# First feed-forward step by token block: stationary tokens, block 0 first, and one weight piece split earlier

### What is the reference?

```python
x = x + token_mixer(rmsnorm(x, ln1_g[0]), ...)      # ends in "merged @ w_out"
h = rmsnorm(x, ln2_g[0])                            # (256, 1024)
x = x + (silu(h @ w_gate) * (h @ w_up)) @ w_down    # w_gate, w_up (1024, 2816), w_down (2816, 1024)
```

### Which lines change?

Step 0 runs as four passes with tokens stationary and weights moving: block 0 gate, block 0 up, block 1 gate, block 1 up. The transposes of block 1 stand between the first and the second pass. The eight filler matmuls ahead of these transposes become three, and the four behind them go. Each block's hidden values come out with tokens on the partitions, so TensorE transposes them (four transposes), between the gate and the up product of step 1. The fourth weight piece is split ahead of the last two copies of the transposed tokens on ScalarE and ahead of the matching subtractions on VectorE. The first turn of the loop (steps 1 and 2) is written out on TensorE.

```diff
+        FIRST_BANK = [(3, 1), (0, 2)]
...
-                norm_transposed(2 * l + 1, (1, 2, 3))
+                norm_transposed(2 * l + 1, (1,))
+                until(base + MIX_PIECES + H - 2)
+                norm_transposed(2 * l + 1, (2, 3))
...
-                    until(q0 + 2 + H)
-                    act.wait_ge(piece_used, q0 + 2)
-                    nc.scalar.activation(sg[:, :], bank[0][:, :], ACT.Silu).then_inc(sg_done, 1)
-                    until(q0 + 4 + H)
-                    act.wait_ge(hf_done, 1)
-                    nc.scalar.copy(fh_hi[:, 0, :, :], hf[:, 0, :].rearrange("p (k t) -> p k t", k=2)).then_inc(fh_h, 1)
+                    for t in range(TB):
+                        if t == 0:
+                            act.wait_ge(first_gate, 1)
+                        else:
+                            act.wait_ge(piece_used, q0 + 2)
+                        nc.scalar.activation(halves(sg[:, 256 * t:256 * t + 256].unsqueeze(1)),
+                                             unturned(bank[FIRST_BANK[t][0]][:, 0:256]), ACT.Silu).then_inc(first_sg, 1)
+                        until(q0 + 2 * t + 2 + H)
+                    act.wait_ge(first_turned, 1)
+                    nc.scalar.copy(by_block(fh_hi[:, 0, :, :]),
+                                   bank[3][:, :].rearrange("p (k t a) -> p k t a", k=2, t=TB)).then_inc(fh_h, 1)
...
                 scaled(n, 3)
+                until(base + MIX_PIECES + H - 2)
                 turned_low(n, 2)
...
                 transposes(2 * l + 1, 0, 1)
-                keep_warm(8, bank[UNIT_BANK["wo0"]])
-                transposes(2 * l + 1, 1, 0)
-                transposes(2 * l + 1, 1, 1)
-                keep_warm(4, bank[UNIT_BANK["wo0"]])
+                if l:
+                    keep_warm(8, bank[UNIT_BANK["wo0"]])
+                    transposes(2 * l + 1, 1, 0)
+                    transposes(2 * l + 1, 1, 1)
+                    keep_warm(4, bank[UNIT_BANK["wo0"]])
+                else:
+                    keep_warm(3, bank[UNIT_BANK["wo2"]])
...
+                    def first_pass(t, u):
+
+                        for half in range(2):
+                            pe.wait_ge(tl_done, 4 + 2 * t + half + 1)
+                            w = pair(piece(q0 + 2 * u + half), lambda a: a.rearrange("p (k n) -> p k n", k=4))
+                            for k in range(4):
+                                kk = 4 * half + k
+                                ins = mm3(bank[FIRST_BANK[t][u]][:, 0:256],
+                                          (xt_hi[:, kk, t * P:(t + 1) * P], xt_lo[:, kk, t * P:(t + 1) * P]),
+                                          pair(w, lambda a: turns(a[:, k, :])), kk == 0, kk == KT - 1)
+                            if t == TB - 1:
+                                ins.then_inc(piece_used, 1)
+                        if t == 0:
+                            ins.then_inc((first_gate, first_up)[u], 1)
+                        pe.wait_ge(lo_done, q0 + 2 * u + 2)
...
-                    up(q0, (None,) * 4, None, ready=4)
+                    def first_hidden_turned():
+
+                        pe.wait_ge(first_hf, TB)
+                        for k in range(2):
+                            for t in range(TB):
+                                ins = nc.tensor.transpose(bank[3][:, (2 * k + t) * P:(2 * k + t + 1) * P],
+                                                          hf[:, 0, 256 * t + k * P:256 * t + (k + 1) * P], ident)
+                        ins.then_inc(first_turned, 1)
+
+                    first_pass(0, 0)
+                    transposes(1, 1, 0)
+                    transposes(1, 1, 1)
+                    first_pass(0, 1)
+                    first_pass(1, 0)
+                    first_pass(1, 1)
...
-                    with pe.Fori(0, (STEPS - 1) // 2) as r:
+                    q = q0 + 4
+                    pe.wait_ge(first_sg, TB)
+                    up(q, (None,) * 4, None, first_hidden_turned)
+                    down(q + 4, 0, (None, None), 1)
+                    q = q0 + 10
+                    up(q, (None,) * 4, 2)
+                    down(q + 4, 1, (None, None), 2)
+                    with pe.Fori(1, (STEPS - 1) // 2) as r:
```

More of the change, by code:

```diff
@@ L322, in trunk @@
             "ya_made", "ya_h", "ya_l", "yt_h", "yt_l", "mg_made", "mg_h", "mg_l"))
+        first_gate, first_up, first_sg, first_hf, first_turned = (sem(n) for n in (
+            "first_gate", "first_up", "first_sg", "first_hf", "first_turned"))
         sg_done, hf_done, fh_h, fh_l = (sem(n) for n in ("sg_done", "hf_done", "fh_h", "fh_l"))
@@ L346, in unturned, with by_block @@
             return ap.rearrange("p (m a b) -> p m b a", m=blocks, b=2)
+        def by_block(ap):
+            return ap.rearrange("p k (a b) -> p k b a", b=TB)
+        FIRST_BANK = [(3, 1), (0, 2)]
         def own(ap, t):
@@ L1061, in _ @@
                     q0 = FFN_BASE
-                    until(q0 + 4 + H)
-                    hidden(1, 0, q0 + 4)
+                    for t in range(TB):
+                        dve.wait_ge(first_sg, t + 1)
+                        if t == 0:
+                            dve.wait_ge(first_up, 1)
+                        else:
+                            dve.wait_ge(piece_used, q0 + 4)
+                        cols = slice(256 * t, 256 * t + 256)
+                        nc.vector.tensor_tensor(halves(hf[:, 0:1, cols]), halves(sg[:, cols].unsqueeze(1)),
+                                                unturned(bank[FIRST_BANK[t][1]][:, 0:256]), ALU.mult).then_inc(first_hf, 1)
+                        until(q0 + 2 * t + 2 + H)
+                    dve.wait_ge(first_hf, TB)
+                    dve.wait_ge(fh_h, 1)
+                    nc.vector.tensor_tensor(by_block(fh_lo[:, 0, :, :]),
+                                            bank[3][:, :].rearrange("p (k t a) -> p k t a", k=2, t=TB),
+                                            by_block(fh_hi[:, 0, :, :].bitcast(F32)), ALU.subtract).then_inc(fh_l, 1)
+                    dve.sem_inc(sg_done, 1)
+                    dve.sem_inc(hf_done, 1)
                     with dve.Fori(0, (STEPS - 1) // 2) as r:
@@ L1710, in _, with up @@
                 transposes(2 * l + 1, 0, 1)
-                keep_warm(8, bank[UNIT_BANK["wo0"]])
-                transposes(2 * l + 1, 1, 0)
-                transposes(2 * l + 1, 1, 1)
-                keep_warm(4, bank[UNIT_BANK["wo0"]])
+                if l:
[3 more added lines that the diff above has]
+                    keep_warm(4, bank[UNIT_BANK["wo0"]])
+                else:
+                    keep_warm(3, bank[UNIT_BANK["wo2"]])
                 if l == 0:
                     q0 = FFN_BASE
-                    def up(q, counts, free, ready=None):
+                    def first_pass(t, u):
[9 more added lines that the diff above has]
+                                ins.then_inc(piece_used, 1)
+                        if t == 0:
+                            ins.then_inc((first_gate, first_up)[u], 1)
+                        pe.wait_ge(lo_done, q0 + 2 * u + 2)
+                    def up(q, counts, free, between=None):
                         if free is not None:
                             pe.wait_ge(sg_done, free)
-                        channels(bank[0], q, counts=counts[0:2], ready=ready)
+                        channels(bank[0], q, counts=counts[0:2])
+                        if between is not None:
+                            between()
                         if free is not None:
```

### Where does the old version spend its time?

One profiled execution on the slowest core, in us unless ns is written; L12 is line 12 of the kernel. 1 busy time (PEld: TensorE's weight loads), 2 busy tenths in 40 slices (PEclk: granted clock), 3 DMA queues, 4 the chain that ended last, 5 costly groups with the idle time before them and its releaser, 6 DMA issues.

```text
span 1433.7 us, 35214 instructions
## 1 busy us (share of the span) xinstructions
PE 1411.7 (98%) x16271; PEld 890.3 (62%) x16271; DVE 438.5 (31%) x719; ACT 303.6 (21%) x426; POOL 135.2 (9%) x164
## 2 busy tenths in 40 slices
PE   9999999999999999999999999999999999999996
PEld 7999999999999984344344344344344344344344
DVE  5775765555776563110110110110110110110122
ACT  5554454444646431000000000000000000000001
POOL 2650000000363000000000000000000000000000
PEclk9999999999999999999999999999999999999999
DMA  9755555666366455999999999999999999999993
GB/s 318 254 177 177 177 167 191 200 214 202 125 208 204 170 194 219 417 420 418 410 420 413 413 421 410 413 420 410 415 419 408 414 421 407 416 420 410 420 421 159
DMA packets 136220, 462.72 MB, mean 323 GB/s; under 512 B 8515, under 2 KB 74849, under 8 KB 121746
## 3 DMA queue, kind: packets, MB, share of 16 engines
q1 hardware_dynamic: 130498, 449.94, 80.8%
q0 software_dynamic: 2448, 7.90, 1.5%
q10 hardware_dynamic: 3136, 2.75, 0.6%
HBM read 455.70 MB, written 4.86 MB: 321 GB/s over the span
## 4 chain that ended last, share of the span: by engine, by line
PE 96%; DVE 2%; issue 1%; DMA 1%; ACT 0%; SPq 0%; POOLq 0%; DVEq 0%; POOL 0%
PE bank L1425 94%; PE bank L1575 1%; DMA mem<-in_w_in_dram 1%; PE bank L1455 0%; DVE w_lo L740 0%; DVE mem L788 0%; DVE mem L782 0%; ACT mem L537 0%; DVE mem L1006 0%; DVE x L804 0%; PE bank L1669 0%; PE bank L1543 0%; PE bank L1606 0%; DVE xt_lo L795 0%; DVE x L1212 0%
## 5 line engine op out<-in xcount | busy, mean ns | idle before, releaser
L1425 PE MATMUL bank<-mem 128*32 128x448 f32 (+2 forms) x11632 | 876.0, 463 | 0.9 <-DVE mem L1219 0.6
L1425 PEld LDWEIGHTS bank<-mem 128*32 128x32 f32 (+1 forms) x11632 | 381.0, 110 | 495.1 <-issue 377.3
L740 DVE TENSOR_TENSOR w_lo<-mem,w_hi 128x1024 fp32r<-128x1024 f32 x178 | 223.1, 1270 | 127.4 <-ACT w_hi L514 126.5
L1265 DVE TENSOR_TENSOR mem<-mem,bank 128x448 f32<-128x448 f32 x48 | 26.9, 616 | 726.1 <-PE bank L1425 726.1
L1425 PE MATMUL bank<-xt_hi,w_hi 128*128 128x256 f32 x864 | 238.8, 276 | 0.0
L1425 PE MATMUL bank<-xt_hi,w_lo 128*128 128x256 f32 x864 | 237.6, 275 | 0.0
L1425 PE MATMUL bank<-xt_lo,w_hi 128*128 128x256 f32 x864 | 237.6, 275 | 0.0
L514 ACT CAST w_hi<-mem 128x1024 fp32r<-128x1024 f32 x178 | 184.4, 1048 | 173.3 <-PE bank L1425 167.9
L1425 PEld LDWEIGHTS bank<-xt_hi,w_hi 128*128 128x128 f32 x864 | 165.8, 192 | 1.3 <-issue 0.7
L1425 PEld LDWEIGHTS bank<-xt_lo,w_hi 128*128 128x128 f32 x864 | 165.8, 192 | 0.3
L1425 PEld LDWEIGHTS bank<-xt_hi,w_lo 128*128 128x128 f32 x864 | 165.9, 192 | 0.0
(11 more groups left out here) (206 smaller groups left out, 722.5 us busy)
## 6 DMA issues: line engine op xcount, KB each, us to landing
mem<-in_eg_dram SPq DMA_DIRECT2D x128, 896.0 KB, 11.0
mem<-in_eu_dram SPq DMA_DIRECT2D x128, 896.0 KB, 10.8
mem<-in_ed_dram SPq DMA_DIRECT2D x112, 1024.0 KB, 13.1
mem<-in_w_in_dram SPq DMA_DIRECT2D x40, 1024.0 KB, 6.4
mem<-in_fg_dram SPq DMA_DIRECT2D x11, 1024.0 KB, 5.3
mem<-in_fu_dram SPq DMA_DIRECT2D x11, 1024.0 KB, 5.3
mem<-in_fd_dram SPq DMA_DIRECT2D x11, 1024.0 KB, 4.9
mem<-in_w_br_dram SPq DMA_DIRECT2D x8, 1024.0 KB, 5.1
```

The lines of the kernel that those rows point to most:

```text
L740: nc.vector.tensor_tensor(w_lo[:, q % H, :], src, w_hi[:, q % H, :].bitcast(F32), ALU.subtract).then_inc(lo_done, 1)
L1265: nc.vector.tensor_tensor(h, h, by_pair(bank[3 + g]), ALU.mult).then_inc(ehf_done, 1)
L1425: return nc.tensor.matmul(out, lhs, rhs, start=first, stop=last, skip_group_check=True)
```

### How fast was the old version?

| what | value |
|---|---|
| median of 3 runs | 1437.19 us |
| the profiled execution's own time | 1435.53 us |
| its span in the profile | 1433.7 us |
| TensorE matmul busy | 1411.7 us, 98% of the span |
| VectorE busy, ScalarE busy | 438.5 us (31%), 303.6 us (21%) |
| TensorE's share of the chain that ended last | 96% |
| one high part on ScalarE, one low part on VectorE (means) | 1048 ns, 1270 ns |
| idle time of ScalarE ahead of its high parts | 173.3 us, of which 167.9 us ended by TensorE |

### What was predicted before the run?

The prediction took TensorE's chain of waits to bound the kernel behind step 0. Winning 3.3 us, less 0.4 for added transposes, gave 2.9, less 0.1 or 0.2 for releases: 1434.5 us forecast, range 1433.6 to 1436.1.

### Faster or slower?

The kernel needs nearly the same time, 0.22% less.

The changed kernel takes 1432.84 us (median of 9 runs, 1432.19 to 1434.39), the kernel before, run beside it, 1436.75 us (median of 9 runs, 1435.38 to 1437.32). The ratio is 0.9978, with a 95% interval of 0.9969 to 0.9987: 0.22% faster, or 3.2 us, with an interval of 1.9 to 4.5 us. The two medians lie 3.9 us apart, more than that, because the times of each kernel fall into two groups (told under the first experiment) and five of the nine runs of the changed kernel, but three of the nine of before, lie in the faster one. The profiled execution of the changed kernel took 1432.84 us, against 1435.53 us for that of before: 2.7 us less.

The account below looks back on a forecast made before the run.

Parts of the forecast that it names:

- Start of the first of the four passes: Layer 0 seam: block 0's low parts ready at 182.33 plus 0.12 us release, so pass one starts at 182.45.
- End of step 0: Layer 0 feed-forward: after the eight transposes, three more passes of 2.7 us end at 194.0 instead of 197.34, 3.3 us won.
- The fourth piece: Layer 0 step 0: weight piece split on ScalarE and VectorE by about 186.2, before the second pass wants it at 187.3.
- The transposes of the hidden values: Layer 0 step 1: four added transposes on TensorE give back 0.4 us, with no wait expected.
- The strongest way to slower: Steps 1 and 2: late splits make TensorE wait 5.4 us, about 1439.7 us; chance of over 0.2% slower 0.04.
- The sum: Whole change at the layer 0 seam: 2.9 us won, of which small releases between passes may take 0.1 or 0.2.
- its account of the fillers: Layer 0 seam: filler counted within the 5.3 us in which TensorE has no useful work.

Follow-up runs that it names:

- the first experiment: The changed kernel run again with no edit, beside the kernel before: median 1433.50 us, ratio 0.9978 (0.9969 to 0.9987).

### Why was the prediction right on the gain and wrong on the time?

The main cause of the measured outcome is that TensorE now works on block 0 in the stretch in which it waited for block 1. In the changed kernel the first matmul of the feed-forward part starts 4.0 us earlier (182.51 against 186.54 us). From the add behind the mixer's last matmul to step 1's down product it takes 25.08 us in place of 27.89, so 2.81 us are won, and they reach the end whole, since the chain of waits lies on TensorE behind it. With block 1's transposes and the fillers put back ahead of the four passes, and all else as changed, the distance was 28.13 us and the time 1.0003 of before. In the kernel before, with the nine fillers taken away and the old order kept, the distance grew to 29.51 us, so fewer fillers are not the cause of the win.

Point by point:

- Start of the first of the four passes (24 matmuls each, one block's gate or up product), predicted from the end of the low parts of block 0 plus 0.12 us of release: 182.45. Measured 182.51, in an execution that was 0.12 us late at the seam.
- End of step 0, predicted 194.0 from 96 matmuls of 0.112 us and 0.8 us for the eight transposes. Measured 194.21, or 194.09 less the 0.12. The transposes took 0.79.
- The fourth piece, predicted ready at 186.2 and in time. Measured 186.26. This part carries weight: with that piece split late alone TensorE waited 1.68 us and the distance grew by 1.92 us.
- The transposes of the hidden values, predicted to cost 0.4 us with no wait. From step 1's first matmul to its down product it is 11.15 us after (195.09 to 206.24) and 10.72 before (198.21 to 208.93): 0.43.
- The strongest way to slower, in which the weight pieces held until block 1 has used them put the later splits behind and TensorE waits in steps 1 and 2, did not come. VectorE had 4.76 us to spare ahead of the turned hidden values, and the chain holds no wait there. The 2.7 us that it was to cost a piece equal a pass of 24 matmuls; the one wait for a split that a run shows, with the fourth piece split late, held TensorE idle for 1.68 us.
- The sum, 2.9 us less 0.1 or 0.2: measured 2.81 in the traces, and 2.77 and 2.95 between the groups of runs.

The step that failed is the last one: "I predict 1434.5 us, with a range of 1433.6 to 1436.1." The term that was mis-sized is the level from which the 2.7 us were taken. The prediction took the median of three runs, 1437.19 us, and put a range around it that is narrower on the fast side than what the kernel varies by itself. The kernel before has two groups of times, 1.6 us apart (medians 1435.39 and 1436.95 us of 33 runs). All three runs (1436.74 to 1437.25) were of the upper one, while the rows came from a profiled execution of the lower one (1435.53 us). Five of the nine runs of the changed kernel were of its lower group, so its median came out at 1432.84 us, 0.8 us under the range. That count is in part luck: 1432.84 is the slowest of the five, and the next run up, 1433.66 us, lies inside the range. When the changed kernel was run again, five of eleven were in the faster group and the median was 1433.50 us, 0.1 us under the range. The level itself was 0.4 us too high as well, since nine runs of before have a median of 1436.75 us. The sign was there to see: the profiled execution stood 1.2 us under the lowest of the three runs. Taken from 1435.53, the same 2.7 us give 1432.8.

What parted the traced executions of the two groups is TensorE's granted clock in the routing of layer 1, far behind the change. It fell to 0.50 there in three of the eight profiled executions of all kernels, and each of the three lost 1.6 us at that place. Most runs have no trace, so that this holds for all of them is argued, not shown.

The prediction also left the clock out of its account of the fillers. It counted them as time without use. In the kernel before, with nine of the twelve taken away and nothing else changed, the granted clock fell to 0.50 just as step 0 began, and the kernel was 0.19% slower than before. The changed kernel drops them too, but puts real matmuls in their place, and its granted clock is 1.00 throughout 182 to 190 us. That did not change the sum here. How much of a gap the changed kernel could leave is open: with the fourth piece split late it left a pause of 1.95 us between two matmuls, and the clock stayed at 1.00 from 182 to 194 us.

### What carries over to other kernels?

Where an engine waits for the second half of its input, cut the next product by halves and run the first half in the gap; then look for the piece that is now wanted first, since here a late split of one weight piece gave back 1.92 of 2.81 us. Measure such a win as a distance within one execution, from the last thing that is the same to the first behind the change: it came out at 25.07 or 25.08 us in four executions of three kernels with this order, while the changed kernel's whole times scattered by 2.8 us. And before a change of 0.2% is forecast, ask whether the runs at hand and the profiled execution lie in the same group.

### What did the runs show of the hardware?

- The granted clock of TensorE (1.00 is the level of 2.4 GHz, 0.50 that of 1.2 GHz) fell without a long idle stretch. In the routing of the changed kernel's second profiled execution the longest idle time of TensorE just ahead of the fall was 0.56 us, and between the fillers stood ten matmuls of 8 columns (timeline of TensorE below; the clock, 1.00 until 545 us, was at 0.57 from 545 to 546 us and at 0.50 from 546 to 548 us). The same program kept its clock in its first profiled execution, at 1.6 us less. In the kernel with the late split the pause of 1.95 us in the middle of step 0, between dense matmuls, left the clock at 1.00.

```profile
541.24 1.04 PE L1456 MATMUL bank<-zeros 128*128 128x512 f32 x4
542.62 0.39 PE L1858 MATMUL bank<-mem,const 128*128 128x8 f32 x2 [0.35 <-DVE mem L1143]
...
543.54 0.37 PE L1862 MATMUL bank<-mem,const 128*128 128x8 f32 x2
544.47 1.40 PE L1456 MATMUL bank<-zeros 128*128 128x512 f32 x4 [0.56 <-DVE keys L1147]
```

- The Trainium skill, "TensorE: Matmul & The Clock Gate", Part 1, states that "the default state is throttled, and activity releases the throttle", that the clock has two states only, and that the point at which it rises behind a kernel's start differs from run to run. These runs agree on the two states: whole stretches show 1.00 or 0.50, with values between only where a stretch holds a turn. Here a difference between executions shows in the middle of a kernel too, and for the fall: the clock of the same kernel fell in one execution and not in the other.
- Fillers at the seam were worth their place in the kernel before: with nine of twelve gone it lost 0.19%, and its clock fell to 0.50 from 187 to 190 us, behind 2.30 us of idle time, eight transposes and 0.83 us of idle time.
- The first weights took between 6.96 and 7.88 us to land in eight profiled executions. That moves what is behind it (in the execution with 6.96 us the add at the seam comes at 180.29 us, in that with 7.88 us at 181.21), which is why start times in two traces should not be subtracted without a common point.
